# The input phase of a hybrid decoder step: index columns ahead of the others, and every selection round in the same phase

## The chip, the cores and the metric

The kernel runs on one core of one Trainium2 chip. Times are device microseconds (us) of that core. PE is TensorE, DVE is VectorE, ACT is ScalarE, POOL is GpSimd and SP is SyncE; each runs its own program in order, and they meet only at semaphores.

## The reference

One layer of a decoder trunk is computed for a prompt of 1024 rows and for 64 sample rows (8 sequences of 8). Cut to what the change touches:

```python
xn = rmsnorm(h, g_mix)                       # 1024 + 64 rows of 1024
pa, pb, pc = split(xn @ w_in)                # 1024 x 3816, fp32
qc, kc, vc, qx, kx, wx = split(pc)           # qx: 8 heads x 64, kx: 64, wx: 8
kx = layernorm(kx)
score = sum_h relu(qx_h @ kx.T) * wx_h       # causal
idx = top_k(score, 256)                      # the keys each query may see
```

The 3816 columns of `w_in` are those of a recurrence (1696), of a window attention (768), of a sparse attention (768) and, from column `COL_QX` = 3232, the 584 index columns: qx (512), kx (64), wx (8). For each of the 1024 prompt rows the 256 best of the scores are to be kept; what is handed on is a mask (`unsel`) with a large negative number at each key that isn't kept. The first 256 rows need no selection. The projected rows (`proj`) are outputs too, and the later phases read them.

## The kernel before, in words

The program is a row of phases with a barrier between them: `phase_input`, `phase_mix` (the scores of the sample rows in `phase_index_c`, then the recurrence in `phase_rwkv`), two attention phases and the MLP. The change is in the first two.

`phase_input` takes the rows in 9 tiles of 128 (`QT` = 8 prompt tiles, and a last one with 64 live rows, `LIVE`). For each tile t:

- `normed(t)` on ACT squares a row, POOL makes the root (`row_rstd`), ACT scales the row into `xs`. There is one buffer `xin`, so the next x is loaded (`load_x` on SP, L157 to 160) when the tile is normed.
- `turn(t)` on PE (L368) transposes the 8 blocks, `scaled(t)` on ACT copies them with the gain into `xnT`.
- `project(t, c)` on PE (L377) makes 8 chunks of 477 columns, 8 accumulating steps each (in fp32 a step shows as two matmuls), into two PSUM buffers. `stage_out` on ACT (L235) copies a chunk to `stage`, SP stores it.
- `key_norm(t)` on DVE (L294) norms kx and spreads it (`kxd`), with the root on POOL (L205). In the code it stands behind the sums of tile t-1.
- `index(...)` on PE (L401) transposes keys and queries of a tile ("turns") and then makes four pairs of head products into `psI`. `index_read` on ACT copies them with relu, `index_sum` on DVE (L321) adds them up in `score`, causal mask included.
- `select(i, rounds)` on DVE (L338) runs rounds of `max` (eight largest) and `match_replace` (takes them out); 32 rounds give 256. After the last one `unsel` is written, and POOL stores it.

All index work of tile t-1 lies among the chunks of tile t (`slots`): the turns ahead of chunk 2, the pairs ahead of chunks 3 to 6. DVE's order for it is: sums of tile i with some rounds of tile i-1 between the pairs, then `key_norm(t)`, the rest of the rounds of tile i-1, then `FREE[i]` first rounds of tile i.

Tiles 2 to 6 are selected so. For tile 7 the scores alone are made here; POOL writes them to `last_score` in memory (L209). `phase_index_c` loads them into `mix_.last` (L2972) and runs 20 rounds (`round_of`, L1097) on DVE, five ahead of each quarter of its own score copies (L3044). `phase_rwkv` runs the other 12 (L1731 to 1736 and among the levels of its first two tiles), and SP stores that mask (L1258).

Of the kernel before, what the change touches and what calls it, by code (L numbers as in the profile page):

```python
# [46 lines left out]
def phase_input(nc, D):  # L47
# [5 lines left out]
    TURN_AT = 2  # L53

    HEADS_AT = 3
    NEXT_AT = 5
    LIVE = SEQ + 64 - QT * P
    with ExitStack() as ctx:
# [6 lines left out]
        xnT = sb("xnT", [P, 2, KO, P])  # L65
        stage = sb("stage", [P, W_IN])
# [29 lines left out]
        w_in_at = [sem(f"w_in{c}") for c in range(PCH)]  # L96
# [21 lines left out]
        score_out = sem("score_out")  # L118
        stored = [sem(f"stored{c}") for c in range(PCH)]
# [14 lines left out]
        def slots(t):  # L134

            at = {}
            if t == QT:
                at[2] = turns_of(t - 1)
                at[3], at[4] = [("pair", t - 1, 0)], [("pair", t - 1, p) for p in range(1, 4)]
            elif t:  # L140
                at[TURN_AT] = turns_of(t - 1)
                for p in range(4 if t - 1 >= FIRST else 0):
                    at[HEADS_AT + p] = [("pair", t - 1, p)]
            return at

        FREE = [0 if i < FIRST or i == QT - 1 else 7168 // (P * (i + 1)) for i in range(QT)]

        with nc.Block() as block:
            @block.sync
            def _(sp):  # L150
                sp.dma_start(ident[:, :], D["ident"]).then_inc(consts, 16)
                sp.dma_start(gcol[:, :], D["g_mix"]).then_inc(consts, 16)
                sp.dma_start(lng[:, :], D["idx_ln_g"].partition_broadcast(P)).then_inc(consts, 16)
                sp.dma_start(lnb[:, :], D["idx_ln_b"].partition_broadcast(P)).then_inc(consts, 16)
                sp.dma_start(causal[:, :], D["causal"]).then_inc(consts, 16)

                def load_x(t):  # L157
                    if t:
                        sp.wait_ge(xs_at, t)
                    sp.dma_start(xin[:, :], D["x"][t * P:(t + 1) * P, :]).then_inc(x_in, 16)  # L160

                load_x(0)
                for t in range(TILES):
                    if t + 1 < TILES:
                        load_x(t + 1)
                    for c in range(PCH):
                        sp.wait_ge(staged, t * PCH + c + 1)
                        if c == PCH - 1:
                            sp.wait_ge(keyed, t + 1)
                        r = P if t < QT else LIVE  # L170
                        sp.dma_start(D["proj"][t * P:t * P + r, c * CHW:(c + 1) * CHW],
                                     stage[0:r, c * CHW:(c + 1) * CHW]).then_inc(stored[c], 16)
                for c in range(PCH):
                    sp.wait_ge(stored[c], 16 * TILES)

            @block.gpsimd
            def _(pool):
                for c in range(PCH):
                    pool.dma_start(w[:, :, c * CHW:(c + 1) * CHW],
                                   D["w_in"].rearrange("(k p) n -> p k n", p=P)[:, :, c * CHW:(c + 1) * CHW])\  # L180
                        .then_inc(w_in_at[c], 16)
# [11 lines left out]

                def store_unsel(i):
# [4 lines left out]
                row_rstd(0)  # L199
                for t in range(TILES):  # L200
                    if t + 1 < TILES:
                        row_rstd(t + 1)
                    if t - 3 >= FIRST:
                        store_unsel(t - 3)
                    pool.wait_ge(ln_step, t * 5 + 4)  # L205
                    nc.gpsimd.tensor_tensor(rln[:, :], vare[:, :], half[:, :], ALU.pow).then_inc(rln_at, 1)
                store_unsel(QT - 2)
                pool.wait_ge(scores, 8 * (QT - FIRST))
                pool.dma_start(D["last_score"], score[:, :]).then_inc(score_out, 16)  # L209
                pool.wait_ge(unsel_out, 16 * (QT - 1 - FIRST))  # L210
                pool.wait_ge(score_out, 16)

            @block.scalar
            def _(act):
# [11 lines left out]
                def scaled(t):  # L226

                    act.wait_ge(turned, t + 1)
                    if t >= 2:
                        act.wait_ge(chunk_done, (t - 1) * PCH)  # L230
                    for k in range(KO):
                        nc.scalar.activation(xnT[:, t % 2, k, :], psT[:, k // 4, (k % 4) * P:(k % 4 + 1) * P], ACT.Copy,  # L232
                                             scale=gcol[:, k:k + 1]).then_inc(xnT_at, 1)

                def stage_out(t, c):  # L235
                    act.wait_ge(chunk_done, t * PCH + c + 1)
                    if t:
                        act.wait_ge(stored[c], t * 16)
                        if c in (COL_QX // CHW, COL_KX // CHW) and t <= QT:

                            act.wait_ge(index_put, put_no[turns_of(t - 1)[-1]] + 1)
                    if t < QT:
                        dst, src = stage[:, c * CHW:(c + 1) * CHW], psM[:, c % 2, 0:CHW]
                    else:
                        ps_, half_ = (psM, psT)[c // 2 % 2], slice(64 * (c % 2), 64 * (c % 2) + 64)
                        dst, src = stage[0:LIVE, c * CHW:(c + 1) * CHW], ps_[half_, c % 2, 0:CHW]
# [21 lines left out]
                scaled(0)  # L268
                for t in range(QT):
                    at = slots(t)  # L270
                    for c in range(PCH):
                        index_read(at.get(c, []))
                        if c == TURN_AT:
                            normed(t + 1)
                        if c == NEXT_AT:
                            scaled(t + 1)
                        stage_out(t, c)
                at = slots(QT)
                for c in range(0, PCH, 2):
                    index_read(at.get(c // 2, []))  # L280
                    stage_out(QT, c)
                    stage_out(QT, c + 1)
                index_read(at[4])

            @block.vector
            def _(dve):
# [7 lines left out]
                def key_norm(t):  # L294

                    kx = stage[:, COL_KX:COL_KX + 64]
                    dve.wait_ge(staged, (t + 1) * PCH)
                    if t < QT:
                        nc.vector.tensor_scalar(wx[:, t % 2, :], stage[:, COL_WX:], 512.0 ** -0.5, None, ALU.mult)
# [38 lines left out]
                def select(i, rounds):  # L338

                    if not FIRST <= i < QT - 1:  # L340
                        return
# [25 lines left out]
            def _(pe):  # L367
# [9 lines left out]
                def project(t, chunks):  # L377
                    for c in chunks:
                        if t == 0:
                            pe.wait_ge(w_in_at[c], 16)  # L380
                        if t * PCH + c >= 2:
                            pe.wait_ge(staged, t * PCH + c - 1)
                        for k in range(KO):
                            mm = nc.tensor.matmul(psM[:, c % 2, 0:CHW], xnT[:, t % 2, k, :], w[:, k, c * CHW:(c + 1) * CHW],  # L384
                                                  start=(k == 0), stop=(k == KO - 1))
                        mm.then_inc(chunk_done, 1)

                def project_last(s):

                    t, ps_ = QT, (psM, psT)[s % 2]  # L390
                    if s != 1:
                        pe.wait_ge(staged, t * PCH + max(0, 2 * s - 2))
                    for k in range(KO):
                        for b in range(2):
                            c = 2 * s + b
                            mm = nc.tensor.matmul(ps_[64 * b:64 * b + 64, b, 0:CHW], xnT[:, t % 2, k, 0:LIVE],
                                                  w[:, k, c * CHW:(c + 1) * CHW], start=(k == 0), stop=(k == KO - 1))
# [3 lines left out]
                def index(who):  # L401
                    for u in who:
# [8 lines left out]
                        elif u[0] == "queries":  # L411
                            pe.wait_ge(staged, (i + 1) * PCH)
                            for p in range(4):
                                col = COL_QX + P * p
                                mm = nc.tensor.transpose(psI[:, 1, p * P:(p + 1) * P], stage[:, col:col + P], ident[:, :])
# [10 lines left out]
                turn(0)  # L426
                for t in range(QT):
                    pe.wait_ge(xnT_at, (t + 1) * KO)
                    at = slots(t)
                    for c in range(PCH):  # L430
# [2847 lines left out]
```

## Time and profile before

| | us |
|---|---|
| median of 3 runs (3148.3 to 3158.02) | 3149.25 |
| the profiled execution | 3146.62 |
| its span, first to last instruction | 3144.8 |
| input phase, to the first instruction of the next phase | 602.65 |
| recurrence ends, attention begins, about | 1260 to 1280 |

PE is busy for 85% of the span, DVE for 36%, ACT 21%, POOL 12%. The share is a mean over phases with different limits. Nearly all of the time behind 1860 us is the MLP on PE alone. To read what a change in the first phase is worth one goes to that phase: the slices of the page tell in which of them an engine is full, the busy table by stretch tells it with numbers and gives the granted clock of TensorE beside it (1.00 is 2.4 GHz, 0.50 is 1.2 GHz), and the timeline gives the instructions themselves, with the idle time ahead of each and what ended it.

### The profile page before, as it was taken

How to read it: one execution, taken by the hardware profiler on the slowest of the kernel's cores; microseconds unless marked ns; L12 is line 12 of the kernel's file. 1: busy time of each engine (PE TensorE's matmuls, PEld its weight loads, DVE VectorE, ACT ScalarE, POOL GpSimd, SP SyncE). 2: the span in 40 equal slices, each digit the busy share in tenths (PEclk: the TensorE clock that was granted, in tenths of full speed). 3: DMA queues.
4: the chain of work that ended last, by engine and by line, in shares of the span. 5: the costliest groups of instructions: out<-in, count | busy, mean ns of one | idle time of the engine just before them, and what ended most of it. 6: DMA issues, size and time to landing. Idle time of an engine off the chain costs nothing. (4 is left out here: it accounts for less than half of the span.)

```text
span 3144.8 us, 33977 instructions
## 1 busy us (share of the span) xinstructions
PE 2659.9 (85%) x13604; PEld 1693.4 (54%) x13604; DVE 1142.1 (36%) x2070; ACT 666.5 (21%) x1339; POOL 370.1 (12%) x352
## 2 busy tenths in 40 slices
PE   7999995084788888686647759999999999999998
PEld 3444441042567778354425425566666666888843
DVE  0007999565676664485704203200000000000033
ACT  1122221032334444474403200000000000000011
POOL 1000000102443441000016520000000000000000
PEclk9999997586799999798868879999999999999999
DMA  6111110322235343513779772311101102110010
GB/s 237 51 44 49 42 41 17 116 83 53 58 112 172 101 146 111 164 40 90 244 246 346 274 289 100 132 29 40 40 27 40 40 27 93 51 37 22 17 34 33
DMA packets 170291, 305.86 MB, mean 97 GB/s; under 512 B 48536, under 2 KB 121448, under 8 KB 167866
## 3 DMA queue, kind: packets, MB, share of 16 engines
q1 hardware_dynamic: 145154, 175.87, 17.9%
q0 software_dynamic: 23136, 93.01, 8.1%
q10 hardware_dynamic: 1864, 35.08, 3.2%
q8 instruction: 95, 1.56, 0.2%
q14 instruction: 42, 0.34, 0.0%
HBM read 262.76 MB, written 68.29 MB: 105 GB/s over the span
## 5 line engine op out<-in xcount | busy, mean ns | idle before, releaser
L929 PE MATMUL m_B<-m_big,m_wdB 128*128 128x363 f32 (+1 forms) x2112 | 646.0, 468 | 3.2 <-issue 3.2
L929 PEld LDWEIGHTS m_B<-m_big,m_wdB 128*128 128x128 f32 x2112 | 400.4, 190 | 247.9 <-issue 4.8
L384 PE MATMUL i_psM<-i_w,i_xnT 128*128 128x477 f32 x1024 | 418.3, 567 | 2.3 <-ACT i_xnT L232 2.3
L384 PEld LDWEIGHTS i_psM<-i_w,i_xnT 128*128 128x128 f32 x1024 | 192.8, 191 | 213.4 <-issue 206.5
L791 DVE TENSOR_TENSOR m_actT<-m_wdB,m_B 128x363 f32 (+3 forms) x66 | 35.1, 532 | 604.1 <-PE m_B L929 604.1
L683 ACT ACTIVATE m_wdB<-m_B 128x363 f32<-128x363 f32 (+1 forms) x66 | 31.2, 473 | 598.8 <-PE m_B L929 598.8
L971 PE MATMUL m_B<-m_wdA,m_actT 128*128 128x256 f32 x704 | 152.4, 379 | 0.8 <-DVE m_actT L791 0.8
L971 PE MATMUL m_B<-m_wdB,m_actT 128*128 128x256 f32 x704 | 152.6, 379 | 0.0
L971 PEld LDWEIGHTS m_B<-m_wdA,m_actT 128*128 128x128 f32 x704 | 133.7, 190 | 19.5 <-DVE m_actT L791 1.4
L971 PEld LDWEIGHTS m_B<-m_wdB,m_actT 128*128 128x128 f32 x704 | 133.5, 190 | 18.8 <-issue 0.8
L649 POOL TENSOR_TENSOR m_rstd<-m_ms,m_half 128x1 f32<-128x1 f32 x18 | 10.0, 553 | 1133.0 <-DVE m_ms L759 1133.0
L345 DVE MAX8 i_top<-i_work 128x8 f32<-128x384 f32 (+4 forms) x155 | 128.3, 828 | 5.2
L807 DVE TENSOR_TENSOR m_big<-m_B,m_big 128x256 f32<-128x256 f32 (+1 forms) x34 | 14.4, 424 | 307.2 <-PE m_B L971 273.1
L346 DVE MATCH_REPLACE8 i_work<-i_top,i_work 128x384 f32<-128x384 f32 (+4 forms) x155 | 125.4, 809 | 0.0
L894 PE MATMUL m_B<-m_actT 128*128 128x512 f32 x256 | 113.5, 597 | 0.0
L247 ACT ACTIVATE i_stage<-i_psM 128x477 f32<-128x477 f32 (+1 forms) x68 | 38.7, 569 | 332.2 <-PE i_psM L384 320.1
L2839 PE MATMUL c_B<-c_ident,c_Kp 128*128 128x128 f32 x512 | 69.3, 297 | 44.2 <-DMA c_Kp<-c_k,c_pieces 43.4
L1821 PE MATMUL a_B<-a_X,a_LT 128*128 128x128 f32 x656 | 93.9, 290 | 3.2 <-DVE a_X L1677 2.5
L2839 PEld LDWEIGHTS c_B<-c_ident,c_Kp 128*128 128x128 f32 x512 | 62.7, 154 | 58.4 <-DMA c_Kp<-c_k,c_pieces 43.8
L1821 PEld LDWEIGHTS a_B<-a_X,a_LT 128*128 128x128 f32 x656 | 84.9, 202 | 10.9 <-issue 8.8
L1683 DVE TENSOR_TENSOR a_T<-a_B,a_smalls 128x512 f32<-128x512 f32 x82 | 56.3, 691 | 85.1 <-PE a_B L1821 84.7
L2162 DVE TENSOR_SCALAR_CACHE_REDUCE k_over<-k_score,k_cut 128x2056 bf16<-128x2056 f32 x32 | 74.9, 2342 | 23.3 <-DMA b_bias<-table 23.0
(410 smaller groups left out, 3599.9 us busy)
## 6 DMA issues: line engine op xcount, KB each, us to landing
b_Kp<-b_k SPq DMA_DIRECT2D x32, 512.0 KB, 10.9
b_Vp<-b_v SPq DMA_DIRECT2D x32, 512.0 KB, 11.4
o_bk<-b_k ACTq DMA_DIRECT2D x8, 2040.0 KB
o_bv<-b_v ACTq DMA_DIRECT2D x8, 2040.0 KB
i_w<-w_in POOLq DMA_DIRECT2D x8, 1908.0 KB, 29.9
proj<-i_stage SPq DMA_DIRECT2D x64, 238.5 KB, 2.0
m_wdB<-w_gate SPq DMA_DIRECT2D x22, 512.0 KB, 4.0
m_wdB<-w_up SPq DMA_DIRECT2D x22, 512.0 KB, 5.2
```

Source lines behind the costliest of these rows:

```text
L247: nc.scalar.activation(dst, src, ACT.Copy).then_inc(staged, 1)
L345: own(nc.vector.max(top8[:, :], src[:, 0:L]))
L346: own(nc.vector.match_replace(work[:, 0:L], top8[:, :], src[:, 0:L], TAKEN))
L384: mm = nc.tensor.matmul(psM[:, c % 2, 0:CHW], xnT[:, t % 2, k, :], w[:, k, c * CHW:(c + 1) * CHW], start=(k == 0), stop=(k == KO - 1))
L791: nc.vector.tensor_tensor(actT[:, f, r0:r1], sil[:, b, 0:r1 - r0], B[:, 3 + b, 0:r1 - r0], ALU.mult).then_inc(act_at, 1)
L894: mm = nc.tensor.matmul(B[:, b, :], ymT[:, t % 2, k, :], wo[:, k, 512 * b:512 * b + 512], start=(k == 0), stop=(k == KO - 1))
L929: mm = nc.tensor.matmul(B[:, bank, 0:r1 - r0], wgu[:, i, u, k, :], hnT[:, k, r0:r1], start=(k == 0), stop=(k == KO - 1))
L971: mm = nc.tensor.matmul(B[:, n % DBANKS, 0:DW], actT[:, f, t * P:(t + 1) * P], wd[c % 2][:, f, :], start=(f == 0), stop=(f == FF_TILES - 1))
L1683: tt(T1[:, g, :, :], B[:, g, :].rearrange("p (i s) -> p i s", i=4), rep4(sign[:, lev, :], P), ALU.mult).then_inc(t1_at[g], 1)
L1821: tp, mm_ = nc.tensor.transpose, lambda o, l, r, s=True, e=True: nc.tensor.matmul(o, l, r, start=s, stop=e)
L2162: own(v.tensor_scalar(self.over[:, :], self.score[:, :], cut, None, ALU.is_ge, ALU.add, accum_out=self.count[:, :]))
L2839: mm = tp(B[:, TURN_BANKS[b % 4], P * j:P * j + P], Kp[:, k % KS, B_W * j + P * i:B_W * j + P * i + P], ident[:, :])
```

## The change

- The index columns become chunks of their own, two of 292 columns (`IW`), and the other 3232 columns seven chunks of 461 or 462 (`NB` = 7). The weights of the index columns are loaded first.
- The index chunks of tile t+3 are projected behind the wide chunks of tile t. Ahead of tile 0 a prologue projects the index chunks of tiles 0, 1 and 2, which means that four tiles are normed, turned and scaled there.
- The index work of tile t+2 (`LEAD` = 2) lies among the wide chunks of tile t: turns ahead of chunk 1, pairs ahead of chunks 2 to 5.
- The index rows get a buffer of their own (`index_rows`, two tiles), stored by POOL (`store_index`). The wide chunks go through a ring of four (`stage`). `xnT` has four tiles.
- All 32 rounds of tiles 2 to 7 run here. `FREE` and `BETWEEN` are written out as tables: `FREE[t]` rounds of tile t behind its own sums, `BETWEEN[t]` rounds of tile t-1 after each of the first three pairs of tile t, and what is left of t-1 after the fourth. DVE's order per tile is `key_norm(t)`, sums with those rounds, `FREE[t]` rounds.
- `last_score`, the loads and stores around it and `round_of` with its calls in the two mix phases go away.

Cut to what the steps below speak of:

```diff
-        FREE = [0 if i < FIRST or i == QT - 1 else 7168 // (P * (i + 1)) for i in range(QT)]
+        def slot(t, c):
+            i = t + LEAD
+            if i >= QT:
+                return []
+            if c == 1:
+                return turns_of(i)
+            return [("pair", i, c - 2)] if 2 <= c < 6 else []
+        NORM_AT, TURN_AT, SCALE_AT = 2, 4, 5
+        FREE = {2: 32, 3: 32, 4: 27, 5: 20, 6: 10, 7: 0}
+        BETWEEN = {2: 0, 3: 0, 4: 1, 5: 1, 6: 2, 7: 2}
@@ SP
                 load_x(0)
+                sp.dma_start(lng[:, :], D["idx_ln_g"].partition_broadcast(P)).then_inc(consts, 16)
+                sp.dma_start(lnb[:, :], D["idx_ln_b"].partition_broadcast(P)).then_inc(consts, 16)
+                sp.dma_start(causal[:, :], D["causal"]).then_inc(consts, 16)
+                for t in range(1, LEAD + 2):
+                    load_x(t)
@@ DVE
-                key_norm(0)
-                for t in range(1, TILES):
-                    i = t - 1
-                    rounds = iter(range(FREE[i - 1] if i else 0, KSEL // 8))
-                    for p in range(4 if i >= FIRST else 0):
-                        index_sum(i, p)
-                        select(i - 1, itertools.islice(rounds, (1920 if p < 3 else 4608) // (P * i)))
-                    key_norm(t)
-                    select(i - 1, rounds)
-                    select(i, range(FREE[i]))
+                left = {FIRST - 1: iter(())}
+                for t in range(QT):
+                    key_norm(t)
+                    if t >= FIRST:
+                        left[t] = iter(range(KSEL // 8))
+                        for p in range(4):
+                            index_sum(t, p)
+                            select(t - 1, itertools.islice(left[t - 1], BETWEEN[t] if p < 3 else KSEL))
+                        select(t, itertools.islice(left[t], FREE[t]))
+                key_norm(QT)
+                select(QT - 1, left[QT - 1])
@@ PE
+                for t in range(LEAD + 1):
+                    pe.wait_ge(xnT_at, (t + 1) * KO)
...
+                    project(t, index_no[t, 0], index_cols(0))
+                    turn(t + 1)
...
+                    project(t, index_no[t, 1], index_cols(1))
+                    if 1 <= t:
+                        index(turns_of(t - 1))
                 for t in range(QT):
+                    ahead = t + LEAD + 1
+                    for c in range(NB):
+                        index(slot(t, c))
+                        if c == TURN_AT and t and ahead < TILES:
+                            turn(ahead)
...
+                        project(t, wide_no[t, c], wide_cols(c))
+                    if ahead < TILES:
+                        pe.wait_ge(xnT_at, (ahead + 1) * KO)
+                        if ahead < QT:
+                            for c in range(2):
+                                project(ahead, index_no[ahead, c], index_cols(c))
@@ phase_rwkv, phase_index_c
-                        if j == 0 or j == 1 and lev < 4:
-                            select(1)
...
-                    for k in range(SEL_FIRST // NQ * q, SEL_FIRST // NQ * (q + 1)):
-                        mix_.round_of(dve, k)
```

Unchanged in `index` is that PE waits for the key norm of the tile ahead of its keys:

```python
                        if u[0] == "keys":
                            pe.wait_ge(kxd_at, i + 1)
```

## Rows read from the trace of the kernel before

**Rows 1.** The page's slices of the span: busy tenths in 40 equal slices.

```profile
PE   7999995084788888686647759999999999999998
DVE  0007999565676664485704203200000000000033
```

**Rows 2.** Busy by stretch: stretch, length, busy per engine (instructions), PE clock, DMA share, GB/s.

```profile
500.00:550.00 50.00, 14.65 (x50) 4.63 (x46) 48.44 (x64) 7.88 (x9) 0.58 (x1) 0.62 0.02 7
550.00:600.00 50.00, 0.00 (x0) 0.00 (x0) 43.57 (x64) 0.00 (x0) 1.67 (x3) 0.50 0.05 18
```

**Rows 3.** Timeline, end of the phase: start, length, engine, line, operation [idle before <-releaser].

```profile
595.07 0.63 DVE L350 TENSOR_SCALAR i_unsel<-i_work 128x896 bf16<-128x896 f32 x1
...
602.65 0.95 POOL L2995 MEMSET x_qd<- 128x1024 f32 x1 [5.55 <-POOLq L3240]
```

**Rows 4.** Timeline, the first tile's norm on ACT.

```profile
14.62 1.28 ACT L221 ACT_TABLE_LOAD   x1 [14.62 <-DMA i_xin<-x]
...
18.13 1.15 ACT L224 ACTIVATE i_xs<-i_xin,i_rstd 128x1024 f32<-128x1024 f32 x1 [1.06 <-POOL i_rstd L192]
```

**Rows 5.** Loads of x: issues of the first 60 us (KB, us), and all nine.

```profile
i_xin<-x SPq DMA_DIRECT2D x2, 512.0 KB, 9.6
...
DMA to landing us min/median/max: 3.5/4.0/11.5
```

**Rows 6.** Timeline: a turn, a chunk's copy on ACT, two last-tile chunks, a head pair.

```profile
57.74 1.04 PE L373 MATMUL i_psT<-i_ident,i_xs 128*128 128x128 f32 x8
...
475.71 0.57 ACT L247 ACTIVATE i_stage<-i_psM 128x477 f32<-128x477 f32 x1 [5.83 <-PE i_psM L384]
...
476.43 6.62 PE L396 MATMUL i_psM<-i_w,i_xnT 128*64 128x477 f32 x32 [0.75 <-ACT i_stage L247]
...
496.63 1.99 PE L421 MATMUL i_psI<-i_kxT,i_qxT 64*128 64x512 f32 x8
```

**Rows 7.** The page's costliest groups: 256-column matmuls (count, busy us, mean ns of one).

```profile
L971 PE MATMUL m_B<-m_wdB,m_actT 128*128 128x256 f32 x704 | 152.6, 379 | 0.0
```

**Rows 8.** Timeline of DVE: two successive rounds, 384 columns wide and 1024 columns wide.

```profile
254.87 0.56 DVE L345 MAX8 i_top<-i_work 128x8 f32<-128x384 f32 x1
...
256.12 0.56 DVE L345 MAX8 i_top<-i_work 128x8 f32<-128x384 f32 x1
...
679.85 1.23 DVE L1102 MAX8 a_top<-a_last 128x8 f32<-128x1024 f32 x1
...
682.43 1.23 DVE L1102 MAX8 a_top<-a_last 128x8 f32<-128x1024 f32 x1
```

**Rows 9.** Timeline: two head sums, key norm's first and last instruction, a pair's copy.

```profile
467.86 2.34 DVE L334 SCALAR_TENSOR_TENSOR i_score<-i_relu,i_wx,i_score 128x896 f32<-128x896 f32 x2
...
482.54 0.17 DVE L299 TENSOR_SCALAR i_wx<-i_stage 128x8 f32<-128x8 f32 x1
...
484.98 0.22 DVE L319 TENSOR_TENSOR i_stage<-i_kxs,i_lnb 128x64 f32<-128x64 f32 x1
...
527.98 1.02 ACT L264 ACTIVATE i_relu<-i_psI 128x1024 f32<-128x1024 f32 x1 [21.63 <-DVE i_score L331]
```

**Rows 10.** Timeline, PE's short products ahead of its full work in the next phase.

```profile
639.92 11.15 PE L3058 MATMUL x_B<-x_onehot,x_rel 32*8 32x471 f32 x14 [20.95 <-DVE x_table L3040]
```

**Rows 11.** Busy by stretch of one us, PE alone: busy, clock, DMA, around two returns.

```profile
659.00:660.00 1.00, 1.00 (x4) 0.92 0.85 224
...
1277.00:1278.00 1.00, 0.86 (x1) 0.50 1.03 368
...
1280.00:1281.00 1.00, 1.00 (x5) 0.81 1.01 372
```

**Rows 12.** Timeline, the two mix phases: a copy on DVE, and two waits of PE.

```profile
692.56 2.13 DVE L3049 COPY a_room<-x_B 64x512 f32<-64x512 f32 x2 [2.42 <-PE x_B L3058]
...
791.75 0.40 PE L1829 MATMUL a_B<-a_smalls,a_lora 128*32 128x128 f32 x1 [3.69 <-ACT a_lora L1396]
...
875.47 2.05 PE L1821 MATMUL a_B<-a_T,a_XT 128*128 128x128 f32 x16 [2.00 <-DVE a_T L1683]
```

More of the change, by code:

```diff
@@ L95, in phase_input @@
         consts = sem("consts")
-        w_in_at = [sem(f"w_in{c}") for c in range(PCH)]
+        index_w_in = [sem(f"index_w_in{c}") for c in range(2)]
+        w_in_at = [sem(f"w_in{c}") for c in range(NB)]
         x_in = sem("x_in")
@@ L160, in load_x, with store @@
                     sp.dma_start(xin[:, :], D["x"][t * P:(t + 1) * P, :]).then_inc(x_in, 16)
+                def store(n, t, cols, r):
+                    sp.wait_ge(staged, (wide_no[t, n % NB] if t < QT else last_no[n - QT * NB]) + 1)
+                    sp.dma_start(D["proj"][t * P:t * P + r, cols], stage[0:r, n % RING, 0:cols.stop - cols.start])\
+                        .then_inc(stored[n % RING], 16)
                 load_x(0)
[L163 to L172, printed above, removed]
@@ L173, in _ @@
-                for c in range(PCH):
-                    sp.wait_ge(stored[c], 16 * TILES)
+                sp.dma_start(lng[:, :], D["idx_ln_g"].partition_broadcast(P)).then_inc(consts, 16)
[4 more added lines that the diff above has]
+                for t in range(QT):
+                    for c in range(NB):
+                        store(t * NB + c, t, wide_cols(c), P)
+                        if c == NORM_AT and t + LEAD + 2 < TILES:
+                            load_x(t + LEAD + 2)
@@ L176, in _ @@
+                for c in range(8):
+                    store(QT * NB + c, QT, last_cols(c), LIVE)
+                for n in range(RING):
+                    sp.wait_ge(stored[n], 16 * ((stores - n + RING - 1) // RING))
             @block.gpsimd
             def _(pool):
[L178 to L181, printed above, removed]
+                rows = D["w_in"].rearrange("(k p) n -> p k n", p=P)
@@ L182, in _ @@
+                for c in range(2):
+                    pool.dma_start(w[:, :, index_cols(c)], rows[:, :, index_cols(c)]).then_inc(index_w_in[c], 16)
+                for c in range(NB):
+                    pool.dma_start(w[:, :, wide_cols(c)], rows[:, :, wide_cols(c)]).then_inc(w_in_at[c], 16)
                 nc.gpsimd.memset(half[:, :], -0.5).then_inc(half_at, 1)
@@ L268, in _ @@
                 scaled(0)
-                for t in range(QT):
[L270 to L283, printed above, removed]
+                normed(1)
+                for t in range(LEAD + 1):
+                    index_rows_out(t, 0)
+                    scaled(t + 1)
+                    if t + 2 <= LEAD + 1:
+                        normed(t + 2)
+                    index_rows_out(t, 1)
+                    if 1 <= t:
+                        index_read(turns_of(t - 1))
+                for t in range(QT):
+                    ahead = t + LEAD + 1
+                    for c in range(NB):
+                        index_read(slot(t, c))
+                        if t and ahead < TILES:
+                            if c == NORM_AT:
+                                normed(ahead)
+                            if c == SCALE_AT:
+                                scaled(ahead)
+                        wide_out(t, c)
+                    if ahead < TILES:
+                        for c in range(2):
+                            index_rows_out(ahead, c)
+                for c in range(8):
+                    wide_out(QT, c)
             @block.vector
@@ L1268, in _ @@
                 sp.wait_ge(S["stored"], 16 * TS)
-                for name in ("unsel_out", "score_out", "table_out"):
+                for name in ("score_out", "table_out"):
                     sp.wait_ge(S[name], 16)
@@ L1729, in finish_rows @@
                     tt(out[0:R, :], yc[0:R, :], g3[0:R, j % 3, :], ALU.mult).then_inc(S["out"], 1)
-                rounds = iter(range(SEL_FIRST, KSEL // 8))
-                def select(n):
-                    for _, k in zip(range(n), rounds):
-                        mix_.round_of(dve, k)
                 differ(0)
-                select(1)
                 mix(0)
@@ L2971, in _ @@
                 sp.dma_start(sub[:, :], D["sub"]).then_inc(pages_in, 16)
-                sp.dma_start(mix_.last[:, :], D["last_score"]).then_inc(mix_.S["last_in"], 16)
                 sp.dma_start(ident[:, :], D["ident"]).then_inc(rows_in, 16)
```

214 lines of the change are left out of this document (109 added, 105 removed).

## The prediction

> **What bounds the kernel now.** I read the slices of the page first [rows 1]: TensorE is full in the first six slices (78.6 us each) except a hole in the seventh and eighth, and VectorE is busy from the fourth on, through the hole. The busy table by stretch [rows 2] puts that hole in place: from 500 to 550 us PE works 14.65 us, from 550 to 600 not at all, while VectorE works 48.44 and 43.57 us. The input phase thus ends on VectorE, which is finishing the top-256 rounds of row tile 6. Its last instruction ends at 595.70 and the next phase begins at 602.65 [rows 3], so the hand-over costs 6.95 us. The rounds of tile 7 are not in this phase at all: 20 lie in the phase behind it and 12 in the recurrence after that.
>
> Two questions decide the change. What does VectorE's chain look like when it carries the 32 rounds of tile 7 too, and who waits for it? And what do the later phases gain by losing those rounds?
>
> **The start.** ACT needs all five constants and x of tile 0, which today means 14.62 us, and the normed rows stand at 19.28 [rows 4]. The change issues x ahead of three constants, but ACT waits for all of them beside the same weights, so I keep 14.62; it could be up to 8 us sooner (11.5 us for that load against 3.5 us for the quickest one [rows 5]). Then four tiles are normed in a row through one buffer, each load after the previous norm. Under the weight traffic the second load took 2 x 9.6 - 11.5 = 7.7 us [rows 5], and norming 19.28 - 15.90 = 3.4 us [rows 4]. So xs of tiles 1, 2, 3 stand at 30.4, 41.5 and 52.6. PE's six index chunks fit between them, and behind the last norm come one turn (1.04 us) and one index chunk, so the wide chunks begin at about 57.6.
>
> **PE's prices.** A chunk of 477 columns takes 0.57 + 5.83 = 6.40 us [rows 6]. By columns a wide chunk (461.7) is 6.19 us and an index chunk (292) 3.92. Narrow matmuls could be held up by their weight loads, but 704 matmuls of only 256 columns took 152.6 us, 0.217 each [rows 7], which is 3.96 us for an index chunk: no loss. The last tile is 6.62 us for two chunks of 477, so 4.05 for the index pair and 22.4 for the rest. A head pair is 1.99 us at L = 1024 and goes with L, a turn of x is 1.04, keys and queries (five such transposes) 0.65 [rows 6]. The sum of PE's work is what it was.
>
> **VectorE's prices.** One round (max, match, replace) repeats after 1.25 us at L = 384 and 2.58 at L = 1024 [rows 8], by a line between them 1.52, 1.78, 2.05 and 2.31 for the widths between. The six tiles have 32 rounds each, 368 us in all. A sum of one head is 1.17 us at L = 896, ACT's copy ahead of it 1.02 at L = 1024, a key norm 2.66 from first to last instruction [rows 9]; with L, the tail after a tile's last pair (a copy and two sums) is 1.4 to 3.7 us.
>
> **The new wait.** In the changed code VectorE runs for each tile: key norm, the sums of its four head pairs (with few rounds of the tile before between them), the tail of the tile before, then FREE rounds of its own, and only then the next key norm. PE, at the second chunk of the next tile, waits for just that key norm (kxd) before it transposes the keys. Behind that wait on PE's queue stand six wide chunks and the next index chunks, and ACT and the stores behind them. From a tile's last pair to that wait PE has three wide and two index chunks to do, 3 x 6.19 + 2 x 3.92 = 26.4 us. VectorE has in the same time the tail plus:
> tile 2: 32 rounds, mask, norm = 43.2; tile 3: 51.7; tile 4 (27 rounds) 50.8; tile 5 (2 of tile 4, 20 own) 47.7; tile 6 (6 of tile 5, 10 own) 38.7.
> So PE stands still five times, 18.2, 27.1, 26.7, 24.1 and 15.5 us, 112 us together. In the kernel before the key norm comes ahead of the rest of the rounds, and PE has no such wait; how a wait behind rounds looks is in one row, where ACT stood 21.63 us for a sum of VectorE [rows 9].
>
> While PE does the stretch from that wait to the last pair, VectorE has little to do in turn. This stretch is four wide chunks (24.8), keys and queries 0.65, a turn 1.04 (not for tile 2), four pairs and the tail: 29.9, 32.4, 33.8, 35.3, 36.7 and 38.2 us for tiles 2 to 7, 206 in sum. The two engines take turns instead of overlapping. From 63.8 (first wide chunk done) the chain is 206 + 43.2 + 51.7 + 50.8 + 47.7 + 38.7, then for tile 7: 16 rounds of tile 6, the norm of tile 8 and 32 rounds of 2.58, 123.5 us. It ends at 625.6. PE, released the last time at 463.9, has 160 us left and ends at 623.8, so no other order helps.
>
> **The clock.** Where PE thins out and stops, the granted clock is 0.62 in the mean of 50 us, full for about 12 of them, then 0.50 [rows 2], the lower level of 1.2 GHz. The five pauses are of that order, so I let the clock fall in each. Back at work at 1277.1 PE had full clock at 1280.4 [rows 11]: 3.3 us at half speed, 1.7 us lost. In the other case, short products to 651.1 [rows 10] and 128-row work behind them, it came at 659.1 [rows 11]: 8 us, 4 lost. The pauses here end in dense 128-row work, like the first; 2 us each, 10 in all, with 0 and 20 as the ends. Input then ends at 635.6 and the next phase begins at 642.6, 40 us later.
> The Trainium skill ("TensorE: Matmul & The Clock Gate", Part 1) says that for modeling the warm-up costs under 1% of a typical span and need not be fitted. By that rule this term would be dropped and the time would be 10 us less; the rows give 0.3%, so both hold, and at the size in question I keep it.
>
> **What later phases give back.** In the phase after, 20 rounds lie between copies for which VectorE still stands 2.42 us waiting on PE [rows 12] (twice, and never the other way): hidden, worth nothing. In the recurrence 12 rounds remain. Six lie beside the load of the sample states, for which PE stands longer than they last; nothing. One delays the mix of tile 1 and with it ACT's lora, for which PE stands at 791.75 [rows 12]: 2.5 us. Five more lie in the levels of the first tiles. PE waits for VectorE behind two of them, 2.0 us [rows 12] and once more much the same: 4.1 us. The others lie beside ACT's gates, for which PE waits anyway. Together 6.6 us, with 0 and 31 (all twelve) as the outer ends; I take 6.6 because it is what PE's waits show. The load and the store of last_score, the mask store and its wait leave SP and POOL too; none has a waiter, so nothing. POOL's new stores of index rows queue behind the weights once, in the prologue, 1 us at most; later they land in about 2 us with three chunks to spare.
>
> **The sum.** 3146.6 (the profiled execution) + 40 - 6.6 = 3180. The median of the runs is 2.6 us over that execution, so on its scale 3182.
>
> **Rivals.**
> (a) Faster: VectorE is not late at the key norm. Then the 112 us of pauses and their clock go, and the time is about 3061. It decides at 26.4 us between last pair and norm, about 9 to 18 rounds by width in place of the 16 to 32 that the code has there. The durations speak against it. 3%.
> (b) Faster or no change: the freed rounds were on the path of the mix phases more than PE's waits show, because VectorE is the engine that feeds each step there. Price 2.58 us a round, all 32 are 83 us, giving 3106; from 16 rounds on the change pays. Against it: the 20 rounds of the first phase end before the copies' input is there. 4% faster, 4% for about no change.
> (c) Much slower: the clock stays low through a whole stretch after each pause, which doubles some 29 us five times: 3320. Against it both returns in rows 11. 3%.
> (d) The change does its ahead work late: three x loads take 11.5 us each instead of 7.7 under the weights, +11 us, 3193.
>
> **How the numbers follow.** The forecast, 3182, with (d) in it has 86%. Its ends: no clock cost and a start 5 us sooner give 3167; clock cost 4 us a pause and nothing back from the recurrence give 3199. Some 80% lie between, so I hold to this range; (a), (b), (c) lie outside. A measurement here can tell about 0.3% (9.4 us) from no change. Faster by more is (a) and most of (b), 0.07; within is the rest of (b), 0.04; slower by more the others, 0.89.
>
> **What would show it.** In the changed profile: five idle stretches of PE of 15 to 27 us, 75 to 90 us apart, released by VectorE's kxd line; the granted clock at 0.5 at the end of each; VectorE idle in stretches of about 5 us among the pairs; the last rounds of 1024 columns ending at 620 to 645, PE within some 5 us of them; the recurrence shorter by 4 to 9 us. Wrong would be the forecast if PE runs without these pauses, if the phase ends before 603, or if what follows the input phase shrinks by more than 15 us.

## The result and the profile after

| us | before | changed |
|---|---|---|
| median (lowest to highest) of 4 runs each | 3152.96 (3148.3 to 3158.02) | 3180.94 (3178.83 to 3183.1) |
| the profiled execution | 3146.62 | 3178.9 |
| start of the phase behind the input phase | 602.65 | 646.07 |

The ratio is 1.0088, 95% interval 1.0067 to 1.011: the changed kernel is 28 us slower. The forecast was 3182, in a range of 3167 to 3199.

The slices of the page of the changed kernel, to be held against [rows 1]:

```profile
PE   6766779957578888687646859999999999999998
DVE  0566777912266665377613302200000000000033
```

The hole at the end of PE's input phase is gone; in its place the first six slices lie at 6 and 7, while VectorE starts two slices earlier and works through. Five rows of PE's timeline carry the loss (start, length, engine, line, operation, and in brackets the idle time before and what ended it):

```profile
137.39 0.45 PE L460 MATMUL i_psI<-i_ident,i_kxd 128*128 128x128 f32 x1 [18.36 <-DVE i_kxd L373]
224.84 0.45 PE L460 MATMUL i_psI<-i_ident,i_kxd 128*128 128x128 f32 x1 [27.32 <-DVE i_kxd L373]
313.35 0.45 PE L460 MATMUL i_psI<-i_ident,i_kxd 128*128 128x128 f32 x1 [26.85 <-DVE i_kxd L373]
398.45 0.45 PE L460 MATMUL i_psI<-i_ident,i_kxd 128*128 128x128 f32 x1 [24.18 <-DVE i_kxd L373]
475.85 0.45 PE L460 MATMUL i_psI<-i_ident,i_kxd 128*128 128x128 f32 x1 [15.51 <-DVE i_kxd L373]
```

The waits of that phase, of PE (first two rows) and of VectorE (last two), as engine, tile, line, whom it waited for, us in all, times, longest:

```profile
PE i_psI L460 <- DVE i_kxd L373: 112.2, 5, 27.3
PE i_psM L445 <- ACT i_stage L293: 0.7, 1, 0.7
...
DVE i_score L390 <- ACT i_relu L310: 78.5, 18, 6.7
DVE i_score L386 <- ACT i_relu L310: 67.6, 6, 12.0
```

Both engines wait for each other: PE 112.2 us in five places, VectorE 146.1 us in 24, ahead of the head sums. Neither is full, and the phase grows. In the kernel before, PE waited there for copies of head pairs, in three places, and never for kxd:

```profile
PE i_psI L421 <- ACT i_relu L264: 27.6, 3, 23.2
```

The end of the phase in the changed kernel, where [rows 3] stood before:

```profile
639.00 0.69 DVE L404 TENSOR_SCALAR i_unsel<-i_work 128x1024 bf16<-128x1024 f32 x1
639.40 1.03 ACT L293 ACTIVATE i_stage<-i_psM 64x404 f32<-64x404 f32 x2 [4.40 <-PE i_psM L445]
...
646.07 0.95 POOL L3029 MEMSET x_qd<- 128x1024 f32 x1 [5.52 <-POOLq L3272]
```

The next phase begins 43.4 us later than before, and the program ends 32.3 us later (spans 3177.1 and 3144.8). So 11.1 us came back behind the input phase in these two executions. The medians differ by 28 us only, so by them it is 15.4 us, with 8.7 to 22 as the ends of the interval.

### The profile page after: what moved, and what is told of

The parts are those of the page before. It is cut to its first block and busy times, and to the rows that moved or that the text cites. A ratio compares the mean times of both kernels' runs of the same rounds, so it can differ in the third digit from the quotient of the medians.

```text
span 3177.1 us, 34266 instructions
## 1 busy us (share of the span) xinstructions
PE 2663.1 (84%) x13748; PEld 1721.5 (54%) x13764; DVE 1142.4 (36%) x2070; ACT 667.5 (21%) x1349; POOL 376.8 (12%) x362
## 5 line engine op out<-in xcount | busy, mean ns | idle before, releaser
L436 PE MATMUL i_psM<-i_w,i_xnT 128*128 128x462 f32 (+2 forms) x1152 | 428.6, 531 | 2.7 <-ACT i_xnT L265 2.3
L436 PEld LDWEIGHTS i_psM<-i_w,i_xnT 128*128 128x128 f32 x1152 | 221.2, 195 | 197.3 <-issue 176.1
L399 DVE MAX8 i_top<-i_work 128x8 f32<-128x384 f32 (+5 forms) x186 | 166.4, 894 | 6.4
L400 DVE MATCH_REPLACE8 i_work<-i_top,i_work 128x384 f32<-128x384 f32 (+5 forms) x186 | 162.8, 875 | 0.0
L460 PE MATMUL i_psI<-i_ident,i_kxd 128*128 128x128 f32 x8 | 3.0, 381 | 112.2 <-DVE i_kxd L373 112.2
L293 ACT ACTIVATE i_stage<-i_psM 128x462 f32<-128x462 f32 (+2 forms) x60 | 33.1, 552 | 294.5 <-PE i_psM L436 285.7
```

The source lines that it names most:

```text
L293: nc.scalar.activation(dst, src, ACT.Copy).then_inc(staged, 1)
L399: own(nc.vector.max(top8[:, :], src[:, 0:L]))
L400: own(nc.vector.match_replace(work[:, 0:L], top8[:, :], src[:, 0:L], TAKEN))
L436: mm = nc.tensor.matmul(psM[:, q % 2, 0:cols.stop - cols.start], xnT[:, t % RING, k, :], w[:, k, cols], start=(k == 0), stop=(k == KO - 1))
```

## The experiments

The start of the next phase tells them apart better than the whole time, which moves by several us from execution to execution of one kernel (last section). Each experiment is compared with the kernel before run beside it, whose median was 3153.95 us for experiments 1 to 4, 3152.8 for 5 to 8 and 3150.42 for 9 and 10. These rows are that start of the next phase, the first instruction of POOL there, in the order of the experiments 1, 2, 3, 4, 6 and 7 below:

```profile
655.12 0.95 POOL L3041 MEMSET x_qd<- 128x1024 f32 x1 [4.85 <-POOLq L3284]
566.00 0.95 POOL L3041 MEMSET x_qd<- 128x1024 f32 x1 [4.86 <-POOLq L3284]
540.94 0.95 POOL L3041 MEMSET x_qd<- 128x1024 f32 x1 [4.85 <-POOLq L3284]
620.53 0.95 POOL L3031 MEMSET x_qd<- 128x1024 f32 x1 [6.02 <-POOLq L3274]
531.26 0.95 POOL L2999 MEMSET x_qd<- 128x1024 f32 x1 [5.55 <-POOLq L3244]
523.51 0.95 POOL L3031 MEMSET x_qd<- 128x1024 f32 x1 [103.91 <-POOLq L3274]
```

**1. The key norm ahead of the rounds.** Experiments 1 to 3 replace VectorE's loop of the changed kernel by one list of rounds, `todo`, from which `some(n)` runs the next n, and let POOL store a tile's mask one tile later (the mask of tile t-2 behind the root of tile t); only the three tables differ among them. That later store is no cause of what follows, since experiment 1 has it too and gained nothing. `BETWEEN` is that of the changed kernel in the first two.

```diff
 for t in range(QT):
     key_norm(t)
     if t >= FIRST:
...
+        some(HEAD[t])
+        while todo and todo[0] <= (t - 1, 0):
+            some(1)
         for p in range(4):
             index_sum(t, p)
-            select(t - 1, itertools.islice(left[t - 1], BETWEEN[t] if p < 3 else KSEL))
-        select(t, itertools.islice(left[t], FREE[t]))
+            if p < 3:
+                some(BETWEEN[t])
+        todo.extend((t, r) for r in range(KSEL // 8))
+        some(FREE[t])
...
+HEAD = {2: 0, 3: 32, 4: 32, 5: 27, 6: 22, 7: 16}
-FREE = {2: 32, 3: 32, 4: 27, 5: 20, 6: 10, 7: 0}
+FREE = {2: 0, 3: 0, 4: 0, 5: 0, 6: 0, 7: 0}
```

> The changed kernel with one move: on VectorE the key norm of tile t+1 stands directly behind the head sums of tile t, ahead of all rounds that stood in front of it; all rounds are still done, in the same order. My theory (PE pauses because its next step hangs on VectorE, and each engine idles while the other prepares): the kxd pauses go, but the norm needs the index rows of tile t+1, which PE makes two wide and two index chunks after the last pair (2 x 6.19 + 2 x 3.92 = 20.2 us), so VectorE now idles some 17 us there five times, and its 32 rounds stand ahead of the first head sum of tile t+1. ACT has two buffers for head rows, so the copy of the second pair waits for that sum, and PE, held behind ACT, stands some 25 us per tile again. The phase ends 25 to 45 us later than in the changed kernel: 3205 to 3225. Rival (only the place of the norm matters): the 112 us of pauses and the clock they cost, 10 us, vanish: about 3057.

Measured: 3188.33 us (ratio to before 1.0117, 1.0091 to 1.0142), the next phase at 655.12. The waits of PE and of VectorE there:

```profile
PE i_psI L483 <- ACT i_relu L312: 105.2, 5, 26.4
...
DVE i_wx L357 <- ACT i_index_rows L278: 88.9, 5, 19.1
```

The kxd waits are gone, and five others of the same size have come, in which PE stands behind ACT's copy of a pair and that copy behind VectorE's first sum. VectorE stands 88.9 us in five waits for index rows. The rival, that only the norm's place matters, falls. The theory was too dark by 16 us or more: the phase ended 9 us later, not 25 to 45. The place of the wait shows why: it is the third pair that waits, so the chunk ahead of it is done by then, which I had put behind the wait.

**2. The norm in the middle of the rounds.** The tables: `HEAD` 0, 19, 21, 18, 13, 7 and `FREE` 13, 11, 11, 9, 9, 0 for tiles 2 to 7, `BETWEEN` as in the changed kernel.

> The changed kernel with the rounds between a tile's last head sum and the next tile's first one split in two: 13, 11, 11, 9, 9 of them ahead of the next key norm (16 to 21 us, about as long as PE needs for the next index rows), the rest behind it; the number between the pairs is as it was (0 to 2). Theory: PE's wait for kxd falls from 112 us to under 8. What is behind the norm (19 rounds of 1.25 us to 7 of 2.31) makes the first head sum late: from the last pair PE needs 26.4 + 0.65 + 2 x 6.19 + 1 = 41 us to the point where ACT's copy of the second pair needs that sum; VectorE is there after e.g. 16.7 + 2.7 + 21 x 1.52 = 51 plus its tail, so PE stands some 10 us in each of the first tiles, 30 in sum, and half the gain comes: 3100 to 3130. Rival (norm's place alone): pauses of PE under 10 us in sum, 3057.

Measured: 3102.75 us (0.9846, 0.9823 to 0.9869), the next phase at 566.00. PE's waits:

```profile
PE i_psI L483 <- ACT i_relu L312: 26.4, 4, 10.7
PE i_psI L472 <- DVE i_kxd L375: 1.2, 1, 1.2
```

As the theory said, the norm came in time and a wait was left at the pairs: 26.4 us in four places, 10.7 the longest, where it had 30 in all.

**3. Rounds in every gap.** The tables for tiles 2 to 7:

```diff
+HEAD = {2: 0, 3: 11, 4: 8, 5: 8, 6: 5, 7: 6}
+BETWEEN = {2: 0, 3: 5, 4: 10, 5: 4, 6: 5, 7: 4}
+FREE = {2: 11, 3: 13, 4: 11, 5: 7, 6: 3, 7: 0}
```

> The changed kernel with the same rounds spread so that VectorE has some in every gap: 3 to 13 behind a tile's last head sum, up to 11 between key norm and first sum, 4 to 10 behind each of the first three pairs, rounds of a tile carried past the next tile's last pair where they don't fit. No work is added or removed. Theory: PE has no pause over 3 us; from 56.7 it needs 56 x 6.19 + 10 x 3.92 + 26.5 + 32.8 for the pairs + 8.5 for turns, keys and queries = 454 and ends at 511; VectorE, which needs 368 us of rounds, 40 of sums and 16 of norms behind the first head row at 71 us and idles some 18 in tile 2, can't end ahead of 513 and ends at 515 to 535 with what is left of tile 6 and the 83 us of tile 7 behind PE's last pair at about 385. The next phase starts at 522 to 542 in place of 646: 3055 to 3078. Rival (the look-ahead itself costs, not the order of the rounds): over 3140.

Measured: 3083.8 us (0.9786, 0.9763 to 0.9808), the next phase at 540.94. The first row of PE's waits from 55 us to the end of the phase:

```profile
PE i_psM L457 <- ACT i_stage L295: 0.7, 1, 0.7
```

The phase ended inside the bounds, 105 us sooner than in the changed kernel with the same instructions on PE and the same rounds on VectorE. The whole time is 6 us over its upper bound: behind the input phase this execution took 2538.9 us (3079.8 - 540.94), the changed kernel's 2531.0, with the same code. The bound had been made from one execution of that rest. The phase now ends on VectorE: its last mask is written at 535.26, while PE's last chunks are copied from 518.01 on.

**4. Dose: 30 rounds fewer in one place.**

```diff
 for r in rounds:
+    if i == 3 and r not in (0, KSEL // 8 - 1):
+        continue
...
```

> The changed kernel with 30 of the 32 rounds of row tile 3 left out (first and last stay, so the mask of that tile is not the reference's): 45.6 us less work on VectorE in one of the five places. Theory: only what stands beyond PE's own 26.4 us counts. The pause of 27.3 us before 224.8 goes and with it the half clock behind it (5.7 us at half speed, 2.9 lost), nothing else: 30 us less, 3149 to the changed kernel's 3179. Rival 1 (all rounds are on the path, as VectorE is the bound): 45.6 less, 3133. Rival 2 (VectorE's end is set by its other tiles anyway): under 5 less.

Measured: 3157.49 us, 23.5 less than the changed kernel; the next phase at 620.53, 25.5 sooner. PE's waits:

```profile
PE i_psI L462 <- DVE i_kxd L373: 84.9, 4, 26.9
```

45.6 us of VectorE's work were taken away and 25.5 came back: the one pause of 27.3 us is gone, the other four are as they were. Both rivals fall. Of the 4.5 us that are missing, 1.6 lie at the start (the first release of PE came at 138.95, not 137.39), and the half clock gave nothing back: the four returns that are left lost 10.0 us to it, the five of the changed kernel 10.15 (below).

**5. What the late rounds are worth.** In the kernel before:

```diff
 def round_of(self, dve, k):
+    if k not in (0, KSEL // 8 - 1):
+        return
...
```

(with the two semaphore counts behind it set for two rounds)

> The kernel before with 30 of the 32 rounds of the last selecting tile left out of the two mix phases (the first and the last stay; the mask of tile 7 is not the reference's): what the freed rounds are worth there. My prediction gave 2.5 + 4.1 us, all from the recurrence, nothing from the 20 rounds of the phase ahead of it: 3146. In the changed kernel the lead of the phases grew by 11.1 us in all (43.4 at the start of the next phase, 32.3 at the end): 2.9 in the first of these phases, 4 in the recurrence to 905 us, 4 at its end and in the hand-over. If all of that came from the rounds, 11 less than before: 3142. Rival (VectorE feeds every step there): 30 x 2.58 = 77 less, 3076.

Measured: 3147.35 us against 3152.8 for before beside it (0.9983, 0.9974 to 0.9992), so 5.4 us less, 2.5 to 8.2. The 6.6 us of the prediction lies in that interval; 11 and 77 do not. In its trace the phase with the 20 rounds took as long as before (from POOL's first instruction there to its first one in the recurrence 127.3 us, before 126.2): nothing for them.

**6 and 7. The look-ahead without the rounds.** In both kernels `select` got `if r not in (0, KSEL // 8 - 1): continue`; in the kernel before `round_of` as in experiment 5 too.

> The kernel before with two of 32 rounds in every selecting tile, the late ones of tile 7 too (all masks differ from the reference's): what is left when VectorE is never late. In before PE ends its pairs at 540.5 and has waited 27.6 us for head sums; without these its last pair ends at 513, the last sum at about 518, and the next phase starts at about 526 in place of 602.65. With 6.6 to 11 from the late rounds: 3146.6 - 76 - (7 to 11) = 3060 to 3064.

> The changed kernel with two of 32 rounds in every selecting tile (all masks differ from the reference's): the cost of the look-ahead by itself, against the kernel before cut in the same way. Theory (the look-ahead costs next to nothing, its loss is all in the pauses): the 112 us of pauses and the 10 us of half clock go, PE ends at about 516 and the next phase starts at 524: 3057, within 8 us of the kernel before cut in this way. Rival (four norms in a row at the start and the narrower chunks cost): over 15 us slower than that one.

Measured: 3074.2 us (0.9759, 0.9744 to 0.9774) for before and 3056.93 us (0.9693, 0.9678 to 0.9708) for the changed kernel; the next phases at 531.26 and 523.51. From 55 us to the end of the second one's input phase PE has no wait over 1 us. Cut in this way the changed kernel is the faster one, by 17 us and not within 8: the rival, that the look-ahead costs, falls. In the start of the next phase it is 7.75 us ahead; that is what the look-ahead itself is shown to be worth where VectorE isn't late. The other 9.5 us lie behind the input phase, where executions differ by several us, and were not followed. The kernel before was also 10 us or more slower than I had put it; 5 of them are in the start of its next phase, the others were not followed.

**8. An earlier start.** Experiment 3 with a semaphore of its own for the first two constants:

```diff
-sp.dma_start(ident[:, :], D["ident"]).then_inc(consts, 16)
-sp.dma_start(gcol[:, :], D["g_mix"]).then_inc(consts, 16)
+sp.dma_start(ident[:, :], D["ident"]).then_inc(first, 16)
+sp.dma_start(gcol[:, :], D["g_mix"]).then_inc(first, 16)
...
-act.wait_ge(consts, 80)
+act.wait_ge(first, 32)
```

(PE waits for the same, VectorE for the other three)

> The kernel with spread rounds, and one semaphore more: ACT and PE wait at the start for the transpose's identity and the gains alone, VectorE for the other three constants. In the changed kernel x of tile 0 has landed at 5.21 but ACT waits for causal until 14.35. Theory: the first norm and all behind it start 7.9 us sooner (ACT at 6.5), the wide chunks at about 49 in place of 56.7, as the loads of x keep their 7.5 us each: 6 to 8 us less than the kernel with spread rounds. Rival: x of tiles 1 to 3 or the weights of the index columns (11.7 us from issue to landing) are late instead: under 3 us less.

Measured: 3076.24 us (0.9754, 0.974 to 0.9769), the next phase at 540.19, only 0.75 us sooner. By that start the rival had the size right and the cause wrong. The median fell by 7.6 us, as the theory had it, but the two traces have the same time behind the input phase (2538.9 us in experiment 3, 2538.2 here); what the other 6.8 us are stays open. ACT's timeline has a new wait, and the store of index rows shows what it is: the least, median and longest time from issue to landing of the first three stores.

```profile
55.04 0.41 ACT L279 ACTIVATE i_index_rows<-i_psM 128x292 f32<-128x292 f32 x1 [8.55 <-issue]
...
DMA to landing us min/median/max: 2.4/6.4/18.1
```

The store of tile 0's rows was issued at 36.88 on POOL's queue, where the weights are still under way, and landed 18.1 us later at 55.0, just where ACT goes on: it needs the buffer for tile 2.

**9. A third buffer for index rows.** Experiment 8 with `t % 3` in place of `t % 2` for `index_rows` and `kept`, and the waits from tile 3 on.

> The kernel with spread rounds and early start, and a third buffer for index rows. In the kernel with the early start the store of tile 0's index rows, issued at 36.9 on POOL's queue behind the weights, lands 18.1 us later at 55.0, and ACT, which writes tile 2's rows into that buffer, stands 8.55 us for it. Theory: with a third buffer nothing waits for that store; the first wide chunk begins at about 53 in place of 55.6 and is done by 59 to 60 in place of 63.6, and since VectorE's chain hangs on it, the next phase begins 4 to 5 us sooner, at about 536. Rival: the weights of the first wide chunk are what is late then: under 1 us. In the time of the whole kernel, 4 us is no more than its executions differ by; the phase's start in the trace decides.

Measured: 3070.72 us (0.974, 0.9727 to 0.9754), the next phase at 535.69, 4.5 us sooner. The first wide chunk and the phase's start:

```profile
52.84 0.55 PE L449 MATMUL i_psM<-i_w,i_xnT 128*128 128x461 f32 x1
...
535.69 0.95 POOL L3042 MEMSET x_qd<- 128x1024 f32 x1 [4.91 <-POOLq L3285]
```

With all rounds done this kernel beats both: 80 us less than before in the runs beside it (3150.42), 110 less than the changed kernel.

**10. The load of last_score.** In the kernel before:

```diff
-sp.dma_start(mix_.last[:, :], D["last_score"]).then_inc(mix_.S["last_in"], 16)
 sp.dma_start(ident[:, :], D["ident"]).then_inc(rows_in, 16)
 ...
 sp.dma_start(cmask[:, :], D["cmask"]).then_inc(cmask_in, 16)
+sp.dma_start(mix_.last[:, :], D["last_score"]).then_inc(mix_.S["last_in"], 16)
```

> The kernel before with one move: the load of last_score (512 KB), the third on SP's queue in the phase behind the input phase, is issued behind that phase's other loads. All work is done. Theory: the load is what held up the small loads behind it (knew landed 4.2 us after its issue, 2.9 in the changed kernel without that load), and PE's first product waits for knew: it comes 4.9 us after the phase's start in place of 6.6, and the products of the table some 2 us sooner; this is what the changed kernel gained in that phase, not its 20 rounds. Rival (the rounds): no change there. The whole kernel: 2 us, which its executions can't tell.

Measured: 3151.14 us (1.0005, 0.9993 to 1.0017), no difference in the whole, as expected. The first product of that phase, in before and in this kernel:

```profile
609.24 1.06 PE L3062 MATMUL x_B<-x_ident,x_qrows 64*64 64x64 f32 x8 [67.87 <-DMA x_knew<-proj]
...
607.21 1.06 PE L3062 MATMUL x_B<-x_ident,x_qrows 64*64 64x64 f32 x8 [65.65 <-DMA x_knew<-proj]
```

The phases begin at 602.65 and 602.83, so the product comes 6.6 and 4.4 us behind; knew landed 4.2 and 2.3 us after its issue. The whole phase took 126.2 and 123.8 us, in the changed kernel 123.1. All traces divide in the same way: the three with this load ahead of the others (before, with 20 rounds there, and experiments 5 and 6, with one) took 125.5 to 127.3 us, the nine without it or with it last 123.1 to 123.8, and experiment 10 among these has all 20 rounds. What the changed kernel gained there was this load, not the 20 rounds.

## Why the prediction was right, step by step

**The pauses.** Predicted 18.2, 27.1, 26.7, 24.1 and 15.5 us, 112 in all; measured 18.36, 27.32, 26.85, 24.18 and 15.51, 112.2. They are released by kxd, 77 to 89 us apart. The step that gave them, VectorE's work between a tile's last pair and the next norm less PE's 26.4 us, is borne out by experiment 4 too, where only what stands over 26.4 came back.

**The alternating stretches.** The chain, clock included, gave 136.9 to the first release and then 86.1, 86.6, 85.0, 77.4 and 163.7 to the end of the rounds. Measured: 137.4, 87.5, 88.5, 85.1, 77.4, and 163.8 to 639.69. The sum is 4.1 us over mine (635.6), 3.3 of them in the second and third stretch; 1.3 of these are the clock, which took 2.3 and 3.0 us there for my 2. PE ended within 1 us of VectorE (5 were allowed for), the 24 waits of VectorE at the sums were 6.1 us in the mean (5).

**The clock.** In stretches of one us of PE (stretch, length, busy, granted clock, DMA share, GB/s) around the first, second and third return, for which [rows 11] stood:

```profile
136.00:137.00 1.00, 0.00 (x0) 0.50 0.00 0
137.00:138.00 1.00, 0.61 (x3) 0.50 0.00 0
141.00:142.00 1.00, 1.00 (x2) 0.50 0.00 0
142.00:143.00 1.00, 1.00 (x4) 1.00 0.00 0
...
229.00:230.00 1.00, 1.00 (x3) 0.50 0.00 0
231.00:232.00 1.00, 1.00 (x4) 1.00 0.00 0
...
315.00:316.00 1.00, 1.00 (x3) 0.50 0.50 196
317.00:318.00 1.00, 1.00 (x4) 1.00 0.00 0
```

The clock stands at 0.50 (1.2 GHz) at the end of each pause and is full again 4.6, 5.9, 2.7, 3.0 and 4.1 us later. Half of the work time at the lower level, counted us by us, is 2.3, 3.0, 1.4, 1.5 and 2.0, together 10.15 us; the prediction had 10. The rule of the Trainium skill weighed there ("TensorE: Matmul & The Clock Gate", Part 1), a warm-up under 1% of the span, agrees: it is 0.3%. The third rival, a clock that stays low for a whole stretch, did not come.

**The start.** I kept 14.62 for ACT's first work and said that it could be 8 us sooner. It came at 14.35: x landed at 5.21, but causal, the last of the constants, only then.

```profile
14.35 1.06 ACT L254 ACTIVATE i_xs<-i_xin 128x1024 f32<-128x1024 f32 x1 [7.86 <-DMA i_causal<-causal]
```

The wide chunks began at 56.69, forecast 57.6. One term of the start was mis-sized: "POOL's new stores of index rows queue behind the weights once, in the prologue, 1 us at most". The row of experiment 8 gives 18.1 us for that store. In the changed kernel ACT stood only 2.65 us for it, because the late constants had already put off the work that needs that buffer; experiments 8 and 9 took away first the wait for the constants and then that for the store, and gained 5.25 us together. "DMA: Bandwidth & Descriptors" of the Trainium skill (section "Two DMAs through the same engine are not ordered") says that within one queue of one DMA engine descriptors start in order. The trace of experiment 8 agrees: the slowest load of weights on the same queue landed 45.6 us after its issue, by an estimate from the last of these issues, at about 9, at 54 to 55 too, while the four loads of x, 512 KB each on another queue, took 7.6 us in the median.

**What came back.** Predicted 6.6 us, in the two profiles 11.1. By the medians (15.4) it stays open whether it passed the 15 us that the prediction had named as a sign of being wrong; by the profiles it did not, and the recurrence was 7.9 us shorter (530.4 for 538.3), where 4 to 9 were expected. Three parts can be told. The phase with the 20 rounds got shorter by 3.1 us, of which I had nothing: "The load and the store of last_score ... none has a waiter" was the step that failed. VectorE's first round waits for the load, but it had landed long before (at 607.2; the first round began at 651.67). The small loads behind it on SP's queue had a waiter that was not early, PE's first product; experiment 10 gives 2.4 us for it. The store has one as well: in the kernel before POOL waits for it at the end of the input phase. From the issue of the last mask to the next phase it is 6.66 us there, 6.08 in the changed kernel and 5.39 in experiment 3, where PE is done long before; how much of this difference is the store was not tested. The 20 rounds were worth nothing, as predicted. The late rounds together are worth 5.4 us (2.5 to 8.2) by experiment 5, predicted 6.6. The rest lies within what the recurrence differs by from one execution to the next.

So the sum of 3180 on the profiled scale (measured 3178.9) is right with two small errors against each other: 3.5 us too little at the next phase's start (4.1 in the chain, 0.6 off again in the hand-over, 6.4 for my 6.95), 4.5 too little given back. That the two nearly cancel is luck. The base moved too: the median of before was 3149.25 in the three runs that the forecast went by and is 3152.96 with the fourth, so the forecast change was 33 us and the measured one is 28.

**The rivals.** Rival (a), VectorE not late at the norm, had 3061 and its point of decision at 9 to 18 rounds behind the last pair. The changed tables have 16 to 32 there, so it did not come; experiments 3 and 9, with 3 to 13 ahead of the norm, are that kernel, at 3083.8 and 3070.72. Rival (b), the freed rounds worth up to 83 us, falls with experiment 5. Of (d), loads of x of 11.5 us, nothing came: xs of tiles 1 to 3 stood at 28.4, 39.3 and 51.7, forecast 30.4, 41.5 and 52.6.

## What to carry to other kernels

Where two engines with fixed programs feed each other, look at what stands in the queue ahead of the instruction that the other one waits for: a long run of work that nobody waits for, put ahead of a 2.7 us step that somebody does, cost here 112 us of pauses with neither engine full, and with the same work cut into pieces and put into the gaps PE waited 0.7 us at most. The work itself is not free even so: the phase of experiment 3 ends 17 us later than that of experiment 7, which leaves 30 of 32 rounds out. Moving the awaited step alone only moves the wait to the next one, as experiment 1 shows. A transfer or store without a waiter is still not free if something awaited stands behind it on its queue.

## What was not expected of the hardware

The recurrence takes a different time in each execution of the same code: between the same two instructions on PE, its first product and the first of the attention behind it, the changed kernel took 530.4 us and experiment 7 537.8. From their timelines, two rows each:

```profile
779.12 0.26 PE L1867 MATMUL a_B<-a_smalls,a_lora 64*32 64x64 f32 x1 [12.40 <-ACT a_lora L1447]
1309.53 1.19 PE L2460 MATMUL p_psS<-p_bias,p_flip 128*128 128x512 f32 x1 [15.34 <-DMA p_bias<-table]
...
656.66 0.26 PE L1869 MATMUL a_B<-a_smalls,a_lora 64*32 64x64 f32 x1 [12.39 <-ACT a_lora L1449]
1194.42 2.04 PE L2462 MATMUL p_psS<-p_bias,p_flip 128*128 128x512 f32 x2 [15.67 <-DMA p_bias<-table]
```

And PE by stretches of 10 us, at the same distance from POOL's first instruction of the recurrence, in the changed kernel (first two) and in experiment 7:

```profile
869.00:879.00 10.00, 9.48 (x110) 0.83 0.56 187
879.00:889.00 10.00, 8.48 (x64) 1.00 0.01 2
...
747.00:757.00 10.00, 9.30 (x107) 0.83 0.54 182
757.00:767.00 10.00, 8.73 (x32) 0.51 0.00 0
```

Behind the same return to the upper level the clock stays there in one execution (1.00) and falls back for 10 us in the other (0.51), with PE about equally busy (8.48 and 8.73 us) but at 64 matmuls against 32. Half of those 8.73 us, by this estimate some 4, are part of the 7.4. The 15 runs of before beside experiments 9 and 10 spread over 12.7 us (3142.64 to 3155.33); what causes the difference between executions stays open.
